# Layer 1's head units in another order: scores of two token tiles at a time, weights half a unit sooner, all units written out

**Trace summary.** How to read it: one execution, slowest core, us unless ns; L and a number is a source line. 1 busy time by engine, 2 the same in 40 slices (tenths; PEclk the granted TensorE clock), 3 DMA queues, 4 the chain that set the end, 5 groups by cost and what they waited for, 6 DMA issues and landing times.

```text
span 1159.8 us, 16141 instructions
## 1 busy us (share of the span) xinstructions
PE 1142.5 (99%) x5796; PEld 970.3 (84%) x5796; DVE 692.2 (60%) x1169; ACT 463.4 (40%) x939; POOL 3.0 (0%) x28
## 2 busy tenths in 40 slices
PE   9999999999999999999999999999999999999997
PEld 9989788888888878888999889787888888888886
DVE  6788856556556553338677777846655655643334
ACT  6777644212212222326555565634221221223324
POOL 1000000000000000000000000000000000000000
PEclk9999999999999999999999999999999999999999
DMA  6311023332333223225122111023333332213222
GB/s 219 81 55 56 28 84 109 109 92 89 109 91 90 72 73 106 93 90 164 55 76 89 56 54 55 1 88 114 107 109 89 92 109 88 74 58 105 90 96 104
DMA packets 144524, 101.96 MB, mean 88 GB/s; under 512 B 12041, under 2 KB 137190, under 8 KB 144486
## 3 DMA queue, kind: packets, MB, share of 16 engines
q1 hardware_dynamic: 144462, 101.45, 28.2%
q10 hardware_dynamic: 24, 0.01, 0.0%
HBM read 99.34 MB, written 2.10 MB: 87 GB/s over the span
## 4 chain that ended last, share of the span: by engine, by line
PE 89%; DVE 7%; ACT 2%; issue 1%; DMA 0%; DVEq 0%; ACTq 0%
PE ps L542 22%; PE ps L544 22%; PE ps L543 22%; PE ps L612 15%; PE ps L653 2%; DVE w_lo L1457 2%; PE ps L801 2%; PE ps L827 1%; PE ps L878 1%; ACT prob L1173 1%; DVE den L1546 1%; DVE ot_lo L1695 1%; ACT w_hi L1093 0%; DVE h_lo L1488 0%; PE ps L552 0%
## 5 line engine op out<-in xcount | busy, mean ns | idle before, releaser
L1093 ACT ACTIVATE w_hi<-raw 128x512 fp32r<-128x512 f32 (+2 forms) x204 | 191.7, 970 | 294.9 <-PE ps L544 294.5
L542 PE MATMUL ps<-h_hi,w_lo 128*128 128x512 f32 x704 | 274.8, 390 | 1.3 <-DVE w_lo L1457 1.3
L544 PE MATMUL ps<-h_hi,w_hi 128*128 128x512 f32 x704 | 273.9, 389 | 0.0
L543 PE MATMUL ps<-h_lo,w_hi 128*128 128x512 f32 x704 | 273.9, 389 | 0.0
L1457 DVE TENSOR_TENSOR w_lo<-raw,w_hi 128x512 fp32r<-128x512 f32 (+2 forms) x204 | 222.5, 1113 | 8.8 <-ACT w_hi L1093 8.7
L542 PEld LDWEIGHTS ps<-h_hi,w_lo 128*128 128x128 f32 x704 | 132.1, 188 | 29.4 <-DVE w_lo L1457 1.7
L543 PEld LDWEIGHTS ps<-h_lo,w_hi 128*128 128x128 f32 x704 | 132.1, 188 | 28.0 <-issue 0.5
L544 PEld LDWEIGHTS ps<-h_hi,w_hi 128*128 128x128 f32 x704 | 132.1, 188 | 27.4
L1793 DVE TENSOR_TENSOR normed<-ps,rstd 128x512 f32<-128x512 f32 x44 | 30.4, 692 | 170.1 <-PE ps L544 161.6
L612 PE MATMUL ps<-w_hi,h_lo 128*128 128x384 f32 x368 | 126.2, 343 | 0.5 <-DVE w_lo L1457 0.5
L612 PE MATMUL ps<-w_hi,h_hi 128*128 128x384 f32 x368 | 126.1, 343 | 0.0
(11 more groups left out here) (199 smaller groups left out, 1610.7 us busy)
## 6 DMA issues: line engine op xcount, KB each, us to landing
raw<-in_ffn_w_up SPq DMA_DIRECT2D x88, 512.0 KB, 4.5
raw<-in_ffn_w_down SPq DMA_DIRECT2D x44, 512.0 KB, 3.3
raw<-in_b_w_in SPq DMA_DIRECT2D x24, 512.0 KB, 4.8
raw<-in_a_w_in SPq DMA_DIRECT2D x3, 1024.0 KB, 7.3
raw<-in_a_w_out SPq DMA_DIRECT2D x2, 1536.0 KB, 7.2
raw<-in_b_w_out SPq DMA_DIRECT2D x2, 1536.0 KB, 6.4
x_tok<-in_x SPq DMA_DIRECT2D x4, 512.0 KB, 4.3
out<-x_tok SPq DMA_DIRECT2D x8, 256.0 KB, 2.0
```

Of the source, the lines that this page charges most:

```text
L542: pe.matmul(out_, a_lo, b_hi, start=start, stop=False)
L543: pe.matmul(out_, a_hi, b_lo, start=False, stop=False)
L544: return pe.matmul(out_, a_hi, b_hi, start=False, stop=stop)
L1093: act.activation(w_hi[:, s, at], raw[:, s, at], ACT.Copy).then_inc(hi_done, 1)
```

**Timings so far.**

| what | value |
|---|---|
| time, median of 3 (lowest to highest) | 1159.88 us (1158.69 to 1160.02) |
| profiled execution: its own time, span | 1161.6 us, 1159.8 us |
| TensorE (PE) busy | 1142.5 us, 99% |
| VectorE (DVE) busy | 692.2 us, 60% |
| ScalarE (ACT) busy | 463.4 us, 40% |
| chain of work that ended last | PE 89%, DVE 7%, ACT 2% |
| PE's waits from 480 to 790 us, by releaser | 3.3 us in all, the longest 1.3 us; the longest for VectorE's combined scores (L1577) 1.2 us |
| mean granted clock of TensorE | 0.998 |

**Reference program.**

```python
q, k, v = jnp.split(h @ w_in, 3, axis=-1)          # 8 heads, q and k in two halves of 64, v of 128
q = apply_partial_rope(...); k = apply_partial_rope(...)
sc = jnp.einsum('bqhmd,bkhmd->bhmqk', qb, k) * scale
sc = jnp.where(kchunk[None, :] <= qchunk[:, None], sc, NEG_INF)
p = jax.nn.softmax(sc, axis=-1)
a = p[:, :, 0] - lam * p[:, :, 1]
o = jnp.einsum('bhqk,bkhe->bqhe', a, v)
o = rms_norm(o, subln) * (1.0 - lambda_init)
return o.reshape(...) @ w_out
```

**Patch.** On all three engines the work of a unit is put in another order. TensorE makes the scores of tiles 2 and 3 one behind the other, after the first values product, and the scores of tiles 0 and 1 of the next unit one behind the other, after the second; the numbers of slabs between the steps change. Weight parts 0 and 1 are converted at the end of the unit ahead, parts 2 and 3 in the first half. The loops over pairs of units are replaced by units written out, and the bank of a fill depends on the kind of layer.

TensorE:

```diff
-                n = (4, 4, 4, 2, 2, 1, 3, 3, 1) if more2 else (4, 4, 4, 2, 2, 0, 3, 2, 0) if more else \
-                    (3, 2, 3, 0, 6, 0, 0, 5, 2)
+                n = (5, 2, 4, 2, 3, 2, 3, 1) if more2 else (5, 2, 5, 2, 0, 2, 3, 1) if more else \
+                    (3, 1, 2, 6, 0, 2, 4, 2)
+                run(slabs, n[0])
                 probs_b(u, 0)
-                run(slabs, n[0])
-                scores_b(u, 2)
                 run(slabs, n[1])
                 probs_b(u, 1)
                 run(slabs, n[2])
                 values_b(u, s, 0)
+                scores_b(u, 2)
                 scores_b(u, 3)
-                last_but_one = isinstance(u, int) and u == UB - 2
-                if more:
-                    run(slabs, n[3])
+                run(slabs, n[3])
+                if more:
                     fill_qk("B", u + 1, 0)
-                if last_but_one:
+                    run(slabs, n[4])
                     fill_qk("B", u + 1, 1)
                 probs_b(u, 2)
-                run(slabs, n[4])
-                if more:
-                    if not last_but_one:
-                        fill_qk("B", u + 1, 1)
-                    run(slabs, n[5] + n[6])
+                run(slabs, n[5])
+                probs_b(u, 3)
+                run(slabs, n[6])
+                values_b(u, s, 1)
+                if more:
                     scores_b(u + 1, 0)
-                probs_b(u, 3)
+                    scores_b(u + 1, 1)
                 run(slabs, n[7])
-                values_b(u, s, 1)
-                if more:
-                    scores_b(u + 1, 1)
-                run(slabs, n[8])
```

On each engine the loop goes, and the first unit's weight parts 0 and 1 come ahead of it:

```diff
-            unit_b(0, 0)
-            unit_b(1, 1)
-            with dve.Fori(1, UB // 2 - 1) as r:
-                own.enter(r, PER_UNIT_B * 2, 1)
-                for s in range(2):
-                    unit_b(r * 2 + s, s)
-            own.leave(UB // 2 - 1)
-            unit_b(UB - 2, 0, more2=False)
-            unit_b(UB - 1, 1, more=False, more2=False)
+            for c in range(2):
+                low_after("attnB", 0, c)
+            for u in range(UB):
+                unit_b(u, u % 2, u + 1 < UB, u + 2 < UB)
```

More of the change, by code:

```diff
@@ L65 @@
 ORDER = list(PHASES)
-PER_UNIT_B = 3 + 4 * 4
 R_CONVW, R_CONVB, R_ATTN, R_FFN, R_SUBLN, R_ALL = 0, 66, 88, 96, 104, 105
@@ L291, in pair_cols, with qk_bank @@
             return slice(pair * 2 * P, (pair + 1) * 2 * P)
[L293 to L297, removed]
+        def qk_bank(kind, u, c):
+            return (TB, 2, 3)[c] if u == 0 else (TB, PJ[1], TB)[c] if u == LAST[kind] else TB
         def pj(u, t):
@@ L666, in fill_qk @@
                     pe.wait_ge(tlo_done, fill_no(kind, u, c) - (2 if last and c == 2 else 1))
-                transposes(qk_bank(u, c), range(NT), [qk[:, t, c * P:(c + 1) * P] for t in range(NT)])\
+                transposes(qk_bank(kind, u, c), range(NT), [qk[:, t, c * P:(c + 1) * P] for t in range(NT)])\
                     .then_inc(tr_done, 1)
@@ L855, in unit_b @@
                 values_b(u, s, 0)
+                scores_b(u, 2)
                 scores_b(u, 3)
-                last_but_one = isinstance(u, int) and u == UB - 2
+                run(slabs, n[3])
                 if more:
-                    run(slabs, n[3])
                     fill_qk("B", u + 1, 0)
-                if last_but_one:
+                    run(slabs, n[4])
                     fill_qk("B", u + 1, 1)
                 probs_b(u, 2)
-                run(slabs, n[4])
-                if more:
-                    if not last_but_one:
-                        fill_qk("B", u + 1, 1)
-                    run(slabs, n[5] + n[6])
-                    scores_b(u + 1, 0)
+                run(slabs, n[5])
                 probs_b(u, 3)
-                run(slabs, n[7])
+                run(slabs, n[6])
                 values_b(u, s, 1)
                 if more:
+                    scores_b(u + 1, 0)
                     scores_b(u + 1, 1)
-                run(slabs, n[8])
+                run(slabs, n[7])
                 pe.wait_ge(osq_done, u + 1)
@@ L1067, in _ @@
             start_unit0("B")
-            unit_b(0, 0)
-            unit_b(1, 1)
-            with pe.Fori(1, UB // 2 - 1) as r:
-                for s in range(2):
-                    unit_b(r * 2 + s, s)
-            unit_b(UB - 2, 0, more2=False)
-            unit_b(UB - 1, 1, more=False, more2=False)
+            for u in range(UB):
+                unit_b(u, u % 2, u + 1 < UB, u + 2 < UB)
             out_projection(1)
@@ L1145, in high_qk @@
                 act.wait_ge(tr_done, fill_no(kind, u, c))
-                dst, src = qt_hi[:, c, :], ps[:, qk_bank(u, c), :]
+                dst, src = qt_hi[:, c, :], ps[:, qk_bank(kind, u, c), :]
                 if kind == "A" and c == 2:
@@ L1376, in unit_b @@
                 before = not (isinstance(u, int) and u == 0)
[L1378 to L1384, removed]
+                exps_b(u, 1)
                 if before:
                     rsqrt_head(u - 1)
-                exps_b(u, 1)
                 if more:
                     take("B", u + 1, 1 - s, 1)
+                high_p("B", u, 0)
+                high_p("B", u, 1)
                 if before:
                     high_out_b(u - 1)
-                weights(0)
-                weights(1)
-                high_p("B", u, 1)
                 if more:
                     take("B", u + 1, 1 - s, 2)
-                weights(2)
+                high_after("attnB", u, 2)
+                high_after("attnB", u, 3)
+                if more:
+                    take("B", u + 1, 1 - s, 3)
                 exps_b(u, 2)
                 if more:
-                    take("B", u + 1, 1 - s, 3)
-                weights(3)
+                    high_qk("B", u + 1, 0)
+                exps_b(u, 3)
                 if more:
-                    high_qk("B", u + 1, 0)
+                    high_qk("B", u + 1, 1)
                 high_p("B", u, 2)
[L1405 to L1410, removed]
                 high_p("B", u, 3)
                 if more:
-                    exps_b(u + 1, 0)
+                    high_after("attnB", u + 1, 0)
+                    high_after("attnB", u + 1, 1)
                 act.wait_ge(pv_done, tile_no("B", u, NT - 1))
@@ L1417, in unit_b @@
                     take("B", u + 2, s, 0)
+                if more:
+                    exps_b(u + 1, 0)
             for t in range(NT):
@@ L1421, in _ @@
             first_scores("B", exps_b)
[L1422 to L1428, removed]
+            for c in range(2):
+                high_after("attnB", 0, c)
+            for u in range(UB):
+                unit_b(u, u % 2, u + 1 < UB, u + 2 < UB)
             rsqrt_head(UB - 1)
@@ L1516, in low_qk @@
                 dve.wait_ge(thi_done, fill_no(kind, u, c))
-                dst, src, hi = qt_lo[:, c, :], ps[:, qk_bank(u, c), :], qt_hi[:, c, :].bitcast(F32)
+                dst, src, hi = qt_lo[:, c, :], ps[:, qk_bank(kind, u, c), :], qt_hi[:, c, :].bitcast(F32)
                 if kind == "A" and c == 2:
@@ L1850, in unit_b @@
                 before = not (isinstance(u, int) and u == 0)
[L1852 to L1858, removed]
+                combine_b(u, 1)
                 if before:
                     norm_head(u - 1)
-                combine_b(u, 1)
                 if more:
                     low_v("B", u + 1, 1 - s, 1)
+                low_p("B", u, 0)
@@ L1864, in unit_b @@
+                low_p("B", u, 1)
                 if before:
                     low_out_b(u - 1)
[L1866 to L1869, removed]
                 if more:
                     low_v("B", u + 1, 1 - s, 2)
-                weights(2)
+                low_after("attnB", u, 2)
+                low_after("attnB", u, 3)
+                if more:
+                    low_v("B", u + 1, 1 - s, 3)
+                maxima_b(u, 2)
@@ L1873, in unit_b @@
+                if more:
+                    rope("B", u + 1)
+                maxima_b(u, 3)
                 combine_b(u, 2)
                 if more:
-                    low_v("B", u + 1, 1 - s, 3)
-                    rope("B", u + 1)
-                maxima_b(u, 3)
-                if more:
                     low_qk("B", u + 1, 0)
[L1880 to L1883, removed]
+                combine_b(u, 3)
@@ L1884, in unit_b @@
                 if more:
                     low_qk("B", u + 1, 1)
-                if last_but_one:
-                    weights(3)
-                combine_b(u, 3)
-                if more:
-                    maxima_b(u + 1, 0)
+                low_p("B", u, 2)
                 low_p("B", u, 3)
                 if more:
+                    low_after("attnB", u + 1, 0)
+                    low_after("attnB", u + 1, 1)
+                    maxima_b(u + 1, 0)
+                    if more2:
+                        low_v("B", u + 2, s, 0)
+                    maxima_b(u + 1, 1)
@@ L1893, in unit_b @@
```

(11 more changed lines are left out.)

**Effect.** Slower: a run takes 2.0% more time than it did.

The changed kernel takes 1183.12 us (median of 4 runs, 1180.75 to 1183.93) against 1159.57 us before (median of 4 runs): ratio 1.0197, 95% interval 1.0185 to 1.0209. It is slower by 23.5 us.

What follows compares the result with a forecast made beforehand. TensorE, 99% busy, was taken to bound the kernel. Waits and clock of 4.6 us less 0.3 us gave 4.3 us for each of units 0 to 5, 26 us; the sum was written 1160 + 27 = 1187 us, range 1173 to 1198.

Steps and rivals of the forecast that it cites:

- The wait at the first fill: TensorE, first queries-and-keys fill of units 0 to 5: waits about 2.9 us a unit for VectorE's rotation, behind late tile 3.
- The four terms: Steps from tile 3 to rotation: ScalarE's take about 0.8 us, low values 0.26, maxima about 1.25, rotation 1.2; in all 3.6.
- The second fill: TensorE, units 0 to 5: waits 1.2 us more, 3.7 us of VectorE's work standing against 2.4 us of matmuls.
- The half clock after the wait: TensorE's clock granted at 0.50 after the first fill's wait, costing 0.5 us net in each of units 0 to 5.
- The grouping of the scores: TensorE: spares two of four changes between 128-row and 64-row matmuls per unit, a gain of 0.3 us a unit.
- The last two units: Units 6 and 7: about cancel, as unit 6 waits for combine 2 and unit 7 loses its old wait.
- The other side: TensorE's wait at the fills hidden, only the grouping counting: about 1157 us; chance of faster 0.05.

**Why the prediction was right.**

The time was forecast at 1187 us and measured at 1183.12 us, and the mechanism that was forecast is the one that the runs show. The main cause of the loss is one slab, four matmuls of 0.7 us in all. With eleven slabs ahead of the first values product, tile 3 of the next unit's projection ends behind the paired scores, the rotation of queries and keys, which needs it, is late, and TensorE waits for the rotation. With twelve slabs and nothing else altered the changed kernel took 1160.28 us, the time of the kernel before (ratio 1.0002, interval 0.9992 to 1.0011); with eleven it took 1183.12 us. So 22.8 of 23.5 us hang on it.

- The wait at the first fill (the transposes of the rotated queries) was forecast at 2.9 us a unit, as 3.6 us of tile 3's take, low values, maxima 2 and rotation less the one slab (0.7 us) that TensorE had left. It measured 2.77 us in each of six units, 16.6 us in all, for 3.4 us of such steps. The four terms as they were named add up to 3.5 us, not 3.6, and the 0.8 us from ScalarE's first copy to the low values can't be read from the rows of the kernel before, where 1.56 us lie between them with VectorE busy on other work; in the changed kernel they were 0.76 us. That it was the order of the lists was shown from the other end too: with maxima 2 ahead of the low values on VectorE, and eleven slabs, the wait fell to 1.71 us and the kernel to 1171.2 us.
- The second fill (the keys) was forecast to wait 1.2 us more, for maxima 3, combine 2 and the low part of the first fill: 3.7 us of VectorE's work against 2.4 us of matmuls. This term was too large: at full clock the wait measured 0.6 us, both with twelve slabs and with eleven when TensorE was kept busy with matmuls of no use through the first wait. With twelve slabs the low part ended 3.4 us after the rotation, not 3.7, and the first fill and its twelve matmuls took TensorE 2.75 us, not 2.4.
- The half clock after the wait was put at 0.5 us net. This term was too small: keeping TensorE busy through the wait left the clock at 1.00 and saved 7.2 us, 1.2 us a unit. In the changed kernel the second fill shows no wait at all, because the matmuls ahead of it run so slowly (a start every 0.32 us for every 0.17 us) that the low part is ready first. The two errors, 0.6 us too much at the second fill and 0.7 us too little here, cancelled, and that they did is luck. The Trainium skill ("TensorE: Matmul & The Clock Gate", Terms) prices a throttled stretch at its length times the share of clock that is withheld. By that rule the unit whose mean clock was 0.89 over 30.47 us would lose 3.4 us (an estimate, 0.11 x 30.47). The trace agrees only in part: that unit was 2.0 us longer than one with TensorE kept busy (30.47 - 28.51). Of the 1.4 us between, 0.6 us are the second fill's wait, which the slow matmuls covered, and about 0.4 us the part of the slow stretch that lay in the wait itself; the rest is not accounted for.
- The grouping of the scores was put at a gain of 0.3 us a unit. TensorE's busy time in a unit with twelve slabs is 25.14 us, where it was 25.57 us in a unit of the kernel before: 0.4 us. The starts of the matmuls fit this. In the changed kernel's timeline the first pair of 64-row matmuls behind 128-row ones takes 0.28 us to the next, the second pair 0.17 us:

```profile
602.10 0.44 PE L798 MATMUL ps<-qt_hi,qt_lo 64*128 64x384 f32 x2
...
602.38 0.34 PE L798 MATMUL ps<-qt_lo,qt_hi 64*128 64x384 f32 x2
...
602.55 0.35 PE L798 MATMUL ps<-qt_hi 64*128 64x384 f32 x2
```

  The first 128-row matmul behind the scores likewise takes 0.28 us to the next (603.72 to 604.00), the one behind it 0.18 us. At about 0.11 us a change, the two changes into 64 rows and two out of them that a unit is spared make 0.4 us.
- The last two units were said to about cancel. They came out 1.7 us shorter. Busy time by stretch, units 6 and 7, of the changed kernel and then of the kernel before (us, then PE, PEld, DVE, ACT and POOL busy, PEclk, DMA share, GB/s):

```profile
739.74:765.62 25.88, 23.89 (x152) 20.49 (x151) 19.30 (x45) 14.57 (x38) 0.00 (x0) 1.00 0.01 2
765.62:785.96 20.34, 20.34 (x110) 16.37 (x110) 12.65 (x29) 9.39 (x24) 0.00 (x0) 1.00 0.33 103
```

```profile
716.37:740.23 23.86, 23.50 (x146) 19.34 (x145) 18.39 (x44) 14.06 (x36) 0.00 (x0) 1.00 0.00 1
740.23:764.31 24.08, 22.80 (x110) 17.80 (x111) 13.94 (x28) 10.57 (x24) 0.00 (x0) 0.93 0.28 88
```

Unit 6 does wait (2.0 us of idle time against 0.4), while unit 7 loses its wait of 1.3 us and its slow stretch. The stretch of the changed kernel holds one slab more: at its start two slabs fewer are done than in the kernel before (22 of 24), at its end one fewer (20 of 21). On equal work the two units are thus about 2.4 us shorter.

Together: 2.77 + 0.62 + 1.19 - 0.44 = 4.14 us a unit, where 4.3 were forecast and 29.70 - 25.58 = 4.12 measured. Six times 4.12 us less 2.4 us is 22.3 us; the spans of the two profiled executions differ by 22.4 us, the median times by 23.5. The forecast was 27 us, though six times its 4.3 us is 26. The other side that was named, only the grouping counting, at 1157 us, was not reached even with twelve slabs, where 3.6 us of waits at the second fill are left: 1160.28 - 3.6 is 1156.7 us.

That the units are written out played no part: the kernel before with its units written out took 1159.21 us (interval of the ratio 0.9986 to 1.0006). What the weights that are converted half a unit sooner are worth by themselves is not shown.

**What to carry to other kernels.**

When steps of several in-order lists are moved, count the pieces of filler work ahead of each step: where a tile that others wait for ends one piece behind a long step, everything that stands behind it in the helpers' lists is late by that step, though its own inputs are ready. In such a list, put work that can start now ahead of work whose input is still to come. A wait of the bounding engine costs its own length, and the slower clock behind it may add to it, so price both.

**What the runs showed of the hardware that was not expected.**

Not every wait of TensorE brought the half clock, and its length did not decide it alone. In the changed kernel a wait of 2.77 us was followed by a clock of 0.50 in every unit; from the mean clock of a unit (five whole units), the slow stretch lasted about 3.5 us in three units (0.94 over 29.27 us: twice 0.06 x 29.27) and about 6.7 us in the two others (0.89 over 30.47 us), with the same work around it. With VectorE's maxima of tile 2 put ahead of the work that waits for tile 3, waits of 1.71 us, one in each of six units, left the clock at 1.00. In the last unit of the kernel before, a wait of only 1.25 us was followed by a clock of 0.50 (752 to 754 us):

```profile
751.38 0.86 PE L653 MATMUL ps<-ident,prob 128*128 128x128 f32 x3 [1.25 <-DVE prob L1577]
```

What tells these apart is left open.
